# Two pairs of score batches at a time, heads normalised in pairs, and the pooling map folded into the output projection

### Which function is being tuned?

```python
q, k, v, u, qm = split(rmsnorm(x, g_mix) @ w_in)     # 8 heads of 64; u: 256; qm: 4 heads of 64
# A) for (window, dilation) in (128, 1), (512, 4), (2048, 16): causal window with ALiBi,
#    the three merged by their softmax denominators   -> y_attn (512 wide)
# B) d = trailing mean over 2/4/8/16 tokens - u
y_pool = einsum('bsgc,gce->bsge', d, w_pool) * pool_scale          # 4 groups of 64
# C) softmax(qm km^T / 8) vm over 256 memory tokens   -> y_mem (256 wide)
x = x + concat(y_attn, y_pool, y_mem) @ w_out
a = relu(rmsnorm(x, g_ffn) @ w_ff1)                  # 1024 x 4096
x = x + (a * a) @ w_ff2
return rmsnorm(x, g_final)
```

### What does the change do?

- Scores: outside the first own slot they are computed in fronts of two pairs of batches, four banks, instead of one pair; per 7 pairs of a head pair the fronts hold 1, 2, 2 and 2 pairs, and the memory heads 2 and 2. That makes 18 fronts a slot where there were 32. The first own slot keeps one pair a front.
- Exponentials are steps of their own in the order, at most three pairs ahead of the products with V; P has six buffers instead of four. Both heads of a pair do their products with V one after the other.
- Four score banks and two `ob` banks; transposes on TensorE take a bank from the rotation of the matmul groups (two banks in a mixed slot, six elsewhere, where it was five).
- Normalising: two heads at a time, with two Ln of 64 partitions and one Exp of 128; it stands in the order behind the next exponentials. The next head pair's first product with V has more room ahead of it by a weight in the order.
- Pooling: `w_pool` times `pool_scale` is multiplied once into the rows of `w_out` that it meets (in the first own slot, kept in DRAM); the pooled difference goes straight into `yT`, and the two matmuls of pooling and the two ScalarE copies of each slot are gone.

```diff
-NPB = 4
+NPB = 6
...
-PAIRS = attention_batches()
+def score_fronts(j):
+
+    pairs = attention_batches()
+    if j == NHALO:
+        return [[pair] for pair in pairs]
+    fronts = []
+    for a in range(4):
+        p = pairs[7 * a:7 * a + 7]
+        fronts += [p[0:1], p[1:3], p[3:5], p[5:7]]
+    return fronts + [pairs[28:30], pairs[30:32]]
+
+
+FRONTS = {j: score_fronts(j) for j in range(NHALO, NHALO + NOWN)}
...
+    def attention_items(j):
+
+
+
+        items, waiting, backs, n_exps = [], [], 0, 0
+        for n in range(len(FRONTS[j]) + 1):
+            item = []
+            if n < len(FRONTS[j]):
+                item.append(("scores", j, n))
+                waiting += FRONTS[j][n]
+            items.append((1.2, item))
+            for i, pair in enumerate([None] + (FRONTS[j][n - 1] if n >= 1 else [])):
+                if pair is not None:
+                    item = [("pv", j, *key) for key in pair]
+                    extra = 1.5 if pair[0][1] == 0 and n > 1 else 0.0
+                    items.append(((0.6 if i == 1 else 1.2) + extra, item))
+                    backs += 1
+                while waiting and n_exps < backs + NPB // 2:
+                    item.append(("exps", j, waiting.pop(0)))
+                    n_exps += 1
+                if pair is not None and last_part(*pair[0]):
+                    item.append(("norm", j, pair[0][0] // 2))
+        return items
+
+    def attention(item):
+        for step in item:
+            if step[0] == "pv" and step[3] == 0:
+                flush()
+            w.append(step)
+            if step[0] == "norm":
+                posts.append(("post", *step[1:]))
 
     def mixed_slot(j):
         last = j == NT - 1
         first = j == NHALO
-        n_items = 2 * len(PAIRS) + 2
+        items = attention_items(j)
+        n_items = len(items)
+        share = list(itertools.accumulate(weight for weight, _ in items))
...
+                if g % 16 < 8:
+                    flush()
                 feed_forward(j - 1, g)
+            flush()
...
-            if ai >= n_items:
-                flush()
-            want = min(n_items, -(-(g + 1) * n_items // n_mix))
-            while ai < want:
-                attention(j, ai)
+            while ai < n_items and share[ai] * n_mix <= (g + 1) * share[-1] + 1e-6:
+                attention(items[ai][1])
...
-            if g in (46, 49):
+            if g == 46:
                 w.extend(pool)
                 pool = []
-                w.append(("poolmm", j, (g - 46) // 3))
+                if first:
+                    w.extend(("fold", i, ch) for i in range(2) for ch in range(2))
+                    w.extend(("foldkeep", i) for i in range(2))
...
-        dT = sb("dT", [128, 2, TOK], BF16)
...
-        scp = [psum(f"sc{i}", [128, 512], F32) for i in range(2)]
-        ob = [psum(f"ob{i}", [128, 512], F32) for i in range(3)]
-        tp = psum("tp", [128, 1024], BF16)
+        scp = [psum(f"sc{i}", [128, 512], F32) for i in range(4)]
+        ob = [psum(f"ob{i}", [128, 512], F32) for i in range(2)]
...
-        MMB = [mm[0], mm[1], scp[0], scp[1], ob[2]]
+        MMB = mm + scp
...
-                    tp_free[a] = tpc_done, total.get(id(tpc_done), 0)
                     tp_at[a] = tick(tp_done)
                     tpc_at[a] = tick(tpc_done)
+                    next_bank(step, (tpc_done, tpc_at[a]))
...
-                o = ob[hd % 3]
+                o = ob[hd % 2]
                 bank_of["ob", j, hd] = o
                 if part == 0:
                     freed_at["ob", j, hd] = free_bank.get(id(o))
-                if last_part(hd, part):
-                    rc_at[j, hd] = tick(rc_done, 2)
+            elif kind == "norm":
+                j, pr = a
+                rc_at[j, pr] = tick(rc_done, 3)
+                for hd in (2 * pr, 2 * pr + 1):
                     y_at[j, hd] = tick(y_done)
-                    free_bank[id(o)] = (y_done, y_at[j, hd])
-                    next_tmp(("rc", j, hd), (y_done, y_at[j, hd]))
+                    free_bank[id(bank_of["ob", j, hd])] = (y_done, y_at[j, hd])
+                next_tmp(step, (y_done, y_at[j, 2 * pr + 1]))
...
-                    pair = [(j, *key) for key in PAIRS[n]]
-                    for k in pair:
-                        if freed_at[k] is not None:
-                            pe.wait_ge(*freed_at[k])
-                    batches = [(bank_of[k], score_matmuls(*k)) for k in pair]
-                    for i in range(len(batches[0][1])):
-                        for bank, mms in batches:
-                            sec, keys, q = mms[i]
-                            o = bank[:] if sec is None else bank[:, sec * 128:(sec + 1) * 128]
-                            if len(q.shape) == 3:
-                                o = o.rearrange("p (a b) -> p a b", a=4)
-                            ins = nc.tensor.matmul(o, lhsT=keys, rhs=q, start=True, stop=True)
-                            if i == len(mms) - 1:
-                                ins.then_inc(sc_done, 1)
+                    for pair in FRONTS[j][n]:
+                        batches = []
+                        for key in pair:
+                            k = (j, *key)
+                            if freed_at[k] is not None:
+                                pe.wait_ge(*freed_at[k])
+                            batches.append((bank_of[k], score_matmuls(*k)))
+                        for i in range(len(batches[0][1])):
+                            for bank, mms in batches:
...
-                elif kind == "poolmm":
-                    j, ch = a
-                    pe.wait_ge(s_consts, 48)
-                    pe.wait_ge(pool_done, pool_at[j, len(pool_steps(j)) - 2])
-                    group(step, bank_of[step][:].rearrange("p (r c) -> p r c", r=4), [(wpool[:, ch, :], by_residue(dT[:, ch, :]))])
+                elif kind == "fold":
+                    i, ch = a
+                    slot, landed = piece_slot[("wout", NHALO, 0, i), P_WOUT + i]
+                    pe.wait_ge(*landed)
+                    pe.wait_ge(wpool_done, 2)
+                    w = ring[slot][:].rearrange("p (k c) -> p k c", k=8)
+                    group(step, bank_of[step][:], [(wpool_s[:, ch, :], w[:, 4 + ch, :])])
                 elif kind == "wout":
                     j, tc, ch = a
                     slot, landed = piece_slot[step, P_WOUT + ch]
                     pe.wait_ge(*landed)
                     pe.wait_ge(y_done, y_at[j, 11])
-                    pe.wait_ge(ypool_done, 2 * (j - NHALO + 1))
+                    pe.wait_ge(pool_done, pool_at[j, len(pool_steps(j)) - 2])
+                    pe.wait_ge(fold_done, 4)
                     w = ring[slot][:].rearrange("p (k c) -> p k c", k=8)
                     group(step, bank_of[step][:], [(yT[:, k, tc * 128:(tc + 1) * 128], w[:, k, :]) for k in range(8)])
                 elif kind == "ff1":
...
-                elif kind == "pv" and last_part(a[1], a[2]):
-                    j, hd, _ = a
-                    lo, up = 64 * (hd % 2), 64 - 64 * (hd % 2)
-                    rc = tmp_of["rc", j, hd]
-                    act.wait_ge(pv_done, pv_at[a])
-                    if tmp_free["rc", j, hd] is not None:
-                        act.wait_ge(*tmp_free["rc", j, hd])
-                    nc.scalar.activation(out=rc[lo:lo + 64, :], in_=bank_of["ob", j, hd][up:up + 64, :],
-                                         func=AF.Ln).then_inc(rc_done, 1)
-                    act.wait_ge(rc_done, rc_at[j, hd] - 1)
-                    nc.scalar.activation(out=rc[lo:lo + 64, :], in_=rc[lo:lo + 64, :], func=AF.Exp,
-                                         scale=-1.0).then_inc(rc_done, 1)
-                elif kind == "poolmm":
-                    j, ch = a
+                elif kind == "norm":
+                    j, pr = a
+                    rc = tmp_of[step]
+                    if tmp_free[step] is not None:
+                        act.wait_ge(*tmp_free[step])
+                    for hd in (2 * pr, 2 * pr + 1):
+                        lo, up = 64 * (hd % 2), 64 - 64 * (hd % 2)
+                        act.wait_ge(pv_done, pv_at[j, hd, 6 if hd < 8 else 1])
+                        nc.scalar.activation(out=rc[lo:lo + 64, :], in_=bank_of["ob", j, hd][up:up + 64, :],
+                                             func=AF.Ln).then_inc(rc_done, 1)
+                    act.wait_ge(rc_done, rc_at[j, pr] - 1)
+                    nc.scalar.activation(out=rc[:], in_=rc[:], func=AF.Exp, scale=-1.0).then_inc(rc_done, 1)
+                elif kind == "fold":
+                    i, ch = a
+                    slot = piece_slot[("wout", NHALO, 0, i), P_WOUT + i][0]
+                    if i == 0 and ch == 0:
+                        act.wait_ge(s_consts, 48)
+                        for c in range(2):
+                            nc.scalar.activation(out=wpool_s[:, c, :], in_=aT[:, c, 256:512].bitcast(F32), func=AF.Copy,
```

(118 more changed lines are left out.)

### What did one profiled run look like?

How to read it: one execution, slowest core, us unless ns; L and a number is a source line. 1 busy time by engine, 2 the same in 40 slices (tenths; PEclk the granted TensorE clock), 3 DMA queues, 4 the chain that set the end, 5 groups by cost and what they waited for, 6 DMA issues and landing times.

```text
span 1656.6 us, 30213 instructions; the slowest of 8 cores (1646.3 to 1656.6 us)
## 1 busy us (share of the span) xinstructions
PE 1571.8 (95%) x10000; PEld 768.9 (46%) x10000; DVE 939.8 (57%) x1525; ACT 748.3 (45%) x1481; POOL 59.5 (4%) x103
## 2 busy tenths in 40 slices
PE   3997789999999999999999999999999999999997
PEld 1454434444445444454455444554455444444443
DVE  3656554555666564655575565655475565555434
ACT  2434723445345553555255643556255534463312
POOL 1000000000000000000000000000000010000000
PEclk9998689999999999999999999999999999999999
DMA  9999999997655567644845467446846475224542
GB/s 208 233 195 197 181 151 216 187 178 191 209 140 190 156 192 214 169 145 147 251 141 190 151 204 203 160 122 189 244 139 174 133 230 185 103 103 174 184 151 102
DMA packets 111187, 291.14 MB, mean 176 GB/s; under 512 B 48320, under 2 KB 70080, under 8 KB 88384
## 3 DMA queue, kind: packets, MB, share of 16 engines
q1 hardware_dynamic: 79248, 225.68, 44.7%
q0 software_dynamic: 31792, 63.54, 20.2%
HBM read 278.09 MB, written 39.85 MB: 192 GB/s over the span
## 4 chain that ended last, share of the span: by engine, by line
PE 85%; DMA 5%; ACT 4%; DVE 3%; issue 3%; SPq 0%; ACTq 0%; DVEq 0%; POOL 0%; POOLq 0%
PE mm L685 31%; PE mm L834 25%; PE sc L685 10%; PE ob L685 5%; PE ob L783 5%; PE sc L760 4%; DMA ring<-wscratch 4%; PE ob L795 2%; PE tp L717 1%; DVE hb L940 1%; ACT P L873 1%; PE ob L774 1%; ACT tmp L896 1%; DVE aT L1020 1%; DMA cpc_t<-cpc 1%
## 5 line engine op out<-in xcount | busy, mean ns | idle before, releaser
L834 PE MATMUL mm<-ring,aT 128*128 128x512 bf16 x2048 | 481.6, 381 | 14.9 <-DMA ring<-wscratch 9.8
L685 PE MATMUL mm<-h2T,ring 128*128 128x512 bf16 x2080 | 486.3, 379 | 2.4 <-ACT yT L890 1.9
L873 ACT ACTIVATE P<-sc 128x512 bf16<-128x512 f32 x480 | 260.3, 597 | 238.0 <-PE sc L760 237.2
L1020 DVE TENSOR_TENSOR aT<-tmp 128x512 bf16<-128x512 f32 x256 | 177.1, 692 | 240.6 <-ACT tmp L896 239.3
L834 PEld LDWEIGHTS mm<-ring,aT 128*128 128x128 bf16 x2048 | 194.4, 98 | 229.2 <-issue 34.7
L685 PEld LDWEIGHTS mm<-h2T,ring 128*128 128x128 bf16 x2080 | 194.7, 98 | 207.0 <-issue 8.3
L896 ACT ACTIVATE tmp<-mm 128x512 f32<-128x512 f32 x256 | 152.8, 597 | 292.5 <-PE mm L685 284.1
L1016 DVE TENSOR_TENSOR x<-x,mm 128x512 f32<-128x512 f32 x264 | 181.3, 687 | 169.7 <-PE mm L834 161.1
L994 DVE TENSOR_TENSOR P<-P,E 128x512 bf16<-128x512 bf16 x448 | 183.8, 423 | 61.6 <-ACT P L873 54.0
L783 PE MATMUL ob<-P,Vd 128*128 128x128 bf16 x1280 | 125.6, 228 | 13.5 <-DVE P L994 8.5
L852 ACT ACTIVATE tmp<-x 128x1024 bf16<-128x1024 f32 x78 | 82.5, 1057 | 117.5 <-DVE x L1016 108.5
(11 more groups left out here) (113 smaller groups left out, 1139.1 us busy)
## 6 DMA issues: line engine op xcount, KB each, us to landing
ring<-wscratch SPq DMA_DIRECT2D x173, 1024.0 KB, 7.0
wscratch<-w_ff POOLq DMA_DIRECT2D x16, 1024.0 KB, 70.5
out<-x POOLq DMA_DIRECT2D x31, 512.0 KB, 6.5
x<-xh SPq DMA_DIRECT2D x28, 512.0 KB, 20.2
xa<-xh POOLq DMA_DIRECT2D x21, 512.0 KB, 7.0
x<-xh POOLq DMA_DIRECT2D x19, 512.0 KB, 9.3
Vd<-Vd SPq DMA_DIRECT2D x33, 192.0 KB, 7.0
xa<-xh SPq DMA_DIRECT2D x12, 512.0 KB, 15.6
```

What stands on the lines that cost most here:

```text
L685: ins = nc.tensor.matmul(out_ap, lhsT=l, rhs=r, start=(i == 0), stop=(i == len(pairs) - 1))
L834: ins = nc.tensor.matmul(bank_of[step][:], lhsT=aT[:, fl, tc * 128:(tc + 1) * 128], rhs=w, start=(fl == 0), stop=(fl == 7))
L873: nc.scalar.activation(out=P_of[k][:], in_=bank_of[k][:].rearrange("p (a b) -> p a b", a=4), func=AF.Exp, bias=bias).then_inc(exp_done, 1)
L1020: nc.vector.tensor_tensor(out=aT[:, a[2], :], in0=rt[:], in1=rt[:], op=ALU.mult).then_inc(square_done, 1)
```

### What were the times without the change?

| | |
|---|---|
| median of 3 runs (lowest to highest) | 1652.73 us (1652.19 to 1655.1) |
| the profiled execution's own time, and its span | 1657.73 us, 1656.6 us |
| spans of the 8 cores | 1646.3 to 1656.6 us |
| TensorE busy | 1571.8 us, 95% |
| VectorE busy | 939.8 us, 57% |
| ScalarE busy | 748.3 us, 45% |
| GpSimd busy | 59.5 us, 4% |
| chain of work that ended last | TensorE 85%, DMA 5%, ScalarE 4%, VectorE 3%, issue 3% |

### What happened to the run time?

The kernel now needs 1.0% less time.

The changed kernel takes 1635.79 us against 1653.33 us (medians of 12 runs each). The ratio is 0.9900, with a 95% interval of 0.9883 to 0.9918: 14 to 19 us faster. It leaves out executions in which the cores of one die had a lower granted clock, so it differs a little from the ratio of the medians. The forecast was 1632 us, 1621 to 1645.

What follows compares the result with a forecast made beforehand. TensorE was taken to bound the steady slots. Savings of about 27.5 us, less about 3 us of ring waits, 2 us for `ob` banks and 2 us for transposes, gave net 20.5 us, hence about 1632 us, range 1621 to 1645.

Steps and rivals of the forecast that it cites:

- fewer fronts of 64-row score matmuls: Mixed slots: entering and leaving a front costs about 0.18 us; 14 fewer in each of seven slots save 17.6 us.
- Longer runs of products with V: Products with V in fewer, longer runs may add 2 us to the gain.
- Pooling: Seven slots: pooling matmuls, 0.43 us each, 14 times, save 6.0 us, plus some 2 us of waits for their bank.
- new waits: TensorE: short waits of 2 us for normalisation behind two `ob` banks, and as much for transposes in the two-bank rotation.
- the forecast's way to the other side: Mixed slots: each of 35 head-pair boundaries stalls TensorE 1 us, ending near 1665 us; slower overall had chance 0.06.
- Transposes in the two-bank rotation: Transposes on TensorE now sitting in the two-bank rotation cost 2 us of waits.
- The first own slot comes out even: First own slot: bound by exponentials and weight traffic, so it should neither gain nor lose.
- What slot 5 saves turns into waiting for weights: Slot 5: weights still arriving at 300 to 340 us, so its saving turns mostly into ring waits, about 3 us.

### Why was the prediction right?

**Main cause, as forecast: fewer fronts of 64-row score matmuls.** The kernel is bound by TensorE in the steady slots, and the change merges two pairs of batches in one front, 18 a slot in place of 32. With one pair of batches a front again and all else as changed, the kernel took 1662.0 us where it otherwise took 1634.4 (ratios to the kernel before 1.0023 and 0.9865; both with plain copies in place of the DMA transposes). That is more than the whole gain. A steady slot, one of slots 6 to 10, went from 179.4 to 183.0 us. The Trainium skill, "TensorEngine Tiling (Array Packing)", section Key Properties, says that a change of the tiling mode drains TensorE. It gives no price. This trace agrees: eight matmuls on 64 rows take 0.34 us to the next start and sixteen take 0.56, and an MLP group ahead of them takes 1.83 us instead of 1.73.

**Its size was under-estimated.** I counted 0.18 us a front and 17.6 us for 98 fronts. Between the two kernels themselves, the rows of slot 8 give 1.6 us less for scores and 1.2 less for MLP groups, that is 0.20 us for each of 14 fronts and some 20 us for seven slots. Rows of single fronts give the same 0.20: 0.12 fixed, and 0.08 ahead of it. Put back into the changed order, 14 fronts cost 3.6 us in a steady slot, 0.26 us each, and 26 us over the kernel. Part of the difference is that all 32 fronts follow an MLP group there and 28 did in the kernel before, and the last matmul of such a group takes 0.31 us to the next start instead of 0.22. The rest stands in MLP groups and was not pinned down to single rows.

**Longer runs of products with V: as sized.** I allowed 2 us for them. In slot 8 they went from 15.1 to 14.5 us; with one pair a front again they take 14.8, so 0.2 of the 0.6 us came with the fronts. What is left is 0.4 us a slot, some 2.5 us in all, from one core each.

**Pooling: right for the kernel before.** I took 0.43 us for each pooling matmul plus some waiting, 8 us in all. Slot 8 shows 1.0 us of pooling and about 0.2 of waits, 1.2 us for each of seven slots, 8.4 us. Put back into the changed order it costs 2.1 us a slot, and the kernel took 1651.3 us instead of 1634.4. TensorE spends 1.2 us of the 2.1 on it, and 0.9 are waits of MLP groups behind its turn in the two-bank rotation. The two parts, taken back one at a time, therefore add up to more than the whole change brought (26 and 16 us against 22 in the same form).

**What was not seen: the same bank twice in a row at the start of most mixed slots.** I allowed 4 us for new waits, behind two `ob` banks and behind transposes. The two `ob` banks cost nothing in slots 6 to 10: no wait for a normalised head is left there, and the forecast's way to the other side, 1 us at each of 35 head-pair boundaries, didn't come. Instead the wide rotation of matmul banks grew from five to six. From slot 7 on, the 16 projections now end on the bank that the MLP takes first, and TensorE waits 0.95 us, five times in the kernel. With the other bank first the steady slot takes 178.4 us where it took 179.4. That is 5 us over slots 6 to 10 by the trace; the whole times are too close together to show it. The rows of slot 8 close with it: 1.6 (scores), 1.2 (MLP groups), 0.6 (products with V) and 1.0 us (pooling) less, 0.7 us more of idle time (0.95 for the bank, less the waits of pooling) and 0.2 more elsewhere make 3.5 us, from 183.0 to 179.4.

**Transposes in the two-bank rotation: about as sized.** I allowed 2 us. In the last slot four MLP groups wait 0.49, 0.42, 0.60 and 0.49 us, 2.0 in all, each behind a transpose that took its turn; in the kernel before one wait of 0.56 us stood behind a transpose there. One of the four, in the changed kernel:

```profile
1496.09 0.61 PE L760 MATMUL mm<-ident,hb 128*128 128x128 bf16 x8
1497.20 1.89 PE L882 MATMUL mm<-ring,aT 128*128 128x512 bf16 x8 [0.49 <-DVE x L1073]
```

Slot 5 has another 0.5 us behind transposes, and the first own slot 2.0.

**"The first own slot comes out even" was wrong.** It went from 120.9 to 131.1 us. It has no MLP groups between the steps of attention. By one core each, waits for normalised heads rose from 6.7 us to 9.2 with two `ob` banks instead of three, and waits of the products for the memory heads' exponentials from 0.7 to 3.4; 3.5 us of waits behind the copies of pooling went, but the fold waits 3.1 us for ScalarE to scale the pooling weights and 0.7 more. With four output banks there the slot took 126.5 us; without the fold, 129.0. If the two add, they are 7.3 of the 10.2 us.

**"What slot 5 saves turns into waiting for weights" went the other way.** The waits for the ring fell from 9.3 to 4.0 us, mean over cores. That a later start finds more weights landed is a likely cause, but it isn't shown: in one execution of the changed kernel these waits range from 1.4 to 7.6 us from core to core, and with four output banks slot 5 started 5 us earlier and the waits stayed (5.6 us, 5.5 before). The first own slot and slot 5 together came out at 319.7 us against 319.6. Here the forecast had luck: the loss of 10.2 us that it didn't see was made up by waits for weights that it thought would grow, and by what slot 5 saves like the others. The net forecast of 20.5 us was close to the 17.5 measured in part for that reason, and because the fronts brought more while the repeated bank took 5 us back.

### What carries over to other kernels?

When TensorE is bound, count the changes between matmuls on 64 rows and on 128, not only the matmuls: here each front cost 0.20 to 0.26 us besides its matmuls, and doubling its length paid more than anything else in the change. When the number of banks in a rotation changes, recount on which bank each stage ends and on which the next begins, and expect a wait behind every small operation that takes a turn in a two-bank rotation: here it was 0.2 to 0.7 us each. Read a stage that waits for DMA together with the one ahead of it: here 10.2 us were lost in the one and 10.1 won in the other, 5.3 of them in shorter waits.

### What did the runs show of the hardware that was not expected?

The first own slot is the one in which TensorE waits most, and there the granted clock falls while the DMA queues stay full. The stretch from 210 to 225 us, of the kernel before and then of the changed one (busy time of PE, PEld, DVE, ACT, POOL, granted clock, DMA share, GB/s):

```profile
210.00:225.00 15.00, 11.75 (x39) 4.53 (x40) 4.22 (x8) 4.34 (x9) 0.00 (x0) 0.67 1.02 106
```

```profile
210.00:225.00 15.00, 8.83 (x24) 2.63 (x23) 3.44 (x5) 5.64 (x10) 0.84 (x1) 0.53 1.00 155
225.00:240.00 15.00, 15.00 (x77) 7.08 (x76) 10.32 (x13) 6.22 (x16) 1.59 (x2) 1.00 1.00 110
```

A mean of 0.53 of full speed (2.4 GHz) says that the lower level of 1.2 GHz was granted nearly throughout; in the 15 us behind it TensorE has no gap, and the clock is at its full level. The stretch lies near the end of attention in a slot in which TensorE stood idle for 31 us of 131 (24 of 121 before). Products with V took 29.4 us in that slot and 14.5 in slot 8, for the same count and without the waits, though part of that may be the tail of a matmul ahead of each wait. They took 28.7 us there in the kernel before, and the mean granted clock from 137 to 268 us is 0.79 before and 0.78 changed: the 7 us more of idle time aren't seen to have slowed the matmuls further. In the steady stretches the granted clock is 1.00 in both kernels.
